# The opening of a two-block transformer kernel: other queues and another order for the first loads, sums and products

**Trace summary.** The page is one execution under the profiler, slowest core; times in us unless marked ns, Lnnn a source line. Parts: engine busy times, 40 slices in busy tenths (PEclk is TensorE's granted clock), DMA queues, the critical chain, the costliest instruction groups (busy, mean ns, idle before and its releaser), DMA issues.

```text
span 1607.1 us, 19314 instructions
## 1 busy us (share of the span) xinstructions
PE 1596.4 (99%) x7785; PEld 1343.6 (84%) x7785; DVE 849.0 (53%) x1050; ACT 502.5 (31%) x589; POOL 119.9 (7%) x106
## 2 busy tenths in 40 slices
PE   9999999999999999999999999999999999999998
PEld 7888888888888888888888888888988888888887
DVE  5898764664433344584454444346456544444444
ACT  4554375522222233442222223221323222222222
POOL 0100000020000000000000003135006000000000
PEclk9999999999999999999999999999999999999999
DMA  9544511222222123322222223342212322222332
GB/s 388 193 156 159 208 53 53 80 79 96 87 104 104 66 89 98 116 79 105 99 84 104 91 73 105 98 146 103 80 53 79 105 104 94 89 104 69 95 100 77
DMA packets 30647, 171.35 MB, mean 107 GB/s; under 512 B 3200, under 2 KB 5504, under 8 KB 17152
## 3 DMA queue, kind: packets, MB, share of 16 engines
q1 hardware_dynamic: 26240, 153.80, 27.4%
q0 software_dynamic: 4352, 16.78, 3.1%
HBM read 168.47 MB, written 2.10 MB: 106 GB/s over the span
## 4 chain that ended last, share of the span: by engine, by line
PE 99%; issue 0%; DVE 0%; POOL 0%; ACT 0%; POOLq 0%; DVEq 0%
PE bank L515 98%; PE bank L814 0%; PE bank L870 0%; POOL root L420 0%; PE bank L738 0%; PE bank L1143 0%; DVE y_ffn L2534 0%; ACT tmp L1500 0%; POOLq L123 0%; DVE qd L2111 0%; DVE kd L2111 0%; DVE tmp L2091 0%; DVE y_ffn L2532 0%; ACT mod_rows L1289 0%; DVEq L123 0%
## 5 line engine op out<-in xcount | busy, mean ns | idle before, releaser
L515 PE MATMUL bank<-a_hi,w_all 128*128 128x512 f32 x2490 | 764.7, 390 | 0.0
L515 PEld LDWEIGHTS bank<-a_hi,w_all 128*128 128x128 f32 x2490 | 466.5, 188 | 98.8 <-issue 2.5
L1712 DVE TENSOR_TENSOR w_all<-w_raw,w_all 128x2048 fp32r<-128x2048 f32 x140 | 323.3, 2309 | 360.5 <-ACT w_all L1265 360.3
L515 PE MATMUL bank<-a_lo,w_all 128*128 128x512 f32 x1245 | 477.1, 389 | 0.0
L1265 ACT ACTIVATE w_all<-w_raw 128x2048 fp32r<-128x2048 f32 x142 | 271.7, 1913 | 562.7 <-PE bank L515 562.7
L515 PE MATMUL bank<-g_hi,w_all 128*128 128x512 f32 (+1 forms) x1088 | 331.9, 386 | 0.0
L515 PEld LDWEIGHTS bank<-a_lo,w_all 128*128 128x128 f32 x1245 | 233.7, 188 | 48.8 <-issue 0.5
L515 PEld LDWEIGHTS bank<-g_hi,w_all 128*128 128x128 f32 x1088 | 203.9, 189 | 41.2
L515 PE MATMUL bank<-g_lo,w_all 128*128 128x512 f32 (+1 forms) x544 | 210.2, 386 | 0.0
L515 PEld LDWEIGHTS bank<-g_lo,w_all 128*128 128x128 f32 x544 | 102.5, 188 | 20.6
L515 PE MATMUL bank<-w_all,a_hi 128*128 128x512 f32 (+1 forms) x384 | 108.9, 359 | 0.0
(11 more groups left out here) (289 smaller groups left out, 1339.3 us busy)
## 6 DMA issues: line engine op xcount, KB each, us to landing
w_raw<-in_ffn_in SPq DMA_DIRECT2D x66, 1024.0 KB, 4.8
w_raw<-in_ffn_out SPq DMA_DIRECT2D x24, 768.0 KB, 4.2
mod_raw<-in_mod POOLq DMA_DIRECT2D x16, 1024.0 KB, 5.6
w_raw<-in_ffn_out SPq DMA_DIRECT2D x24, 640.0 KB, 3.9
w_raw<-in_gla_in SPq DMA_DIRECT2D x10, 1024.0 KB, 5.1
w_raw<-in_mix_in SPq DMA_DIRECT2D x10, 1024.0 KB, 4.7
mod_w<-in_mod SPq DMA_DIRECT2D x8, 1024.0 KB, 18.4
w_raw<-in_gla_out SPq DMA_DIRECT2D x4, 1024.0 KB, 4.7
```

The lines of the kernel that those rows point to most:

```text
L515: return pe.matmul(out, lhs, rhs, start=first, stop=last, skip_group_check=True)
L1712: V.tensor_tensor(flat(w_lo[s]), flat(w_raw[s]), flat(w_hi[s]).bitcast(F32), ALU.subtract).then_inc(lo_done[s], 1)
```

**Timings so far.**

| | before |
|---|---|
| time, median of 3 runs | 1610.55 us (1607.83 to 1611.48) |
| span of the profiled execution, first to last instruction | 1607.1 us |
| mean granted TensorE clock | 0.997 |
| TensorE matmul busy | 1596.4 us, 99% of the span |
| VectorE / ScalarE / GpSimd busy | 849.0 / 502.5 / 119.9 us |
| moved by DMA | 171.35 MB, mean 107 GB/s |

**Reference program.**

```python
def rms_norm(x, g):
    return x * lax.rsqrt(jnp.mean(x * x, axis=-1, keepdims=True) + EPS) * g

def modulate(h, shift, scale):
    return h * (1.0 + scale) + shift

silu_c  = jax.nn.silu(c)                       # (1, 1024)
mod_l   = (silu_c @ mod_w + mod_b).reshape(1, 6, 1, 1024)
h_lat   = modulate(rms_norm(lat, norm_g[0]), mod_l[:, 0], mod_l[:, 1])
h_ctx   = modulate(rms_norm(cx,  norm_g[0]), mod_c[:, 0], mod_c[:, 1])
z       = h_lat @ w_in                         # keys, queries, values, gates: 1024 -> 3104
...
```

**Change tried.** Four parts. (1) x's pairs 0 and 1 are loaded from SyncE's queue and pairs 2 and 3 from ScalarE's. (2) The first pair's modulation weights are issued ahead of the first half unit of product weights. (3) x's squares go into four buffers; VectorE adds the two chunks of each of the first three pairs, TensorE sums each pair as it comes and the last two chunks singly, all into one PSUM bank, with sums 64 columns wide instead of one; the fillers ahead of it go from 36 to 14 and 3 single ones. (4) The first products move ahead of the second pair's lines, and that pair's columns move behind the second unit's first products. The context's sums keep their scheme with a function of their own.

```diff
--- before.py
+++ after.py
@@ -71,6 +71,9 @@
 
 
 AHEAD = (3, 4, 5)
+
+
+SUM_W = 64
 
 
 class Counts:
@@ -268,13 +271,14 @@
         x_loaded = [sem(f"x_loaded{i}") for i in range(4)]
         rank_loaded, consts_loaded = sem("rank_weights_loaded"), sem("constants_loaded")
         mix_loaded, stored = sem("mix_constants_loaded"), sem("out_stored")
-        const_set, silu_c_done, mods_done = sem("constants_set"), sem("silu_c_done"), sem("modulation_done")
+        const_set, mods_done = sem("constants_set"), sem("modulation_done")
 
 
         sq_streamed = sem("square_streamed")
 
         y_gained, y_terms, y_mixed = sem("y_gained"), sem("y_terms_summed"), sem("y_times_x_done")
         streamed_sum = sem("streamed_square_summed")
+        x_summed = sem("x_squares_summed")
         var_done, root_done, diag_done = sem("mean_square_done"), sem("inverse_root_done"), sem("diagonal_done")
         y_squared, sum_step = sem("y_squared"), sem("square_sum_step")
         y_scaled, x_added = sem("y_scaled"), sem("x_added")
@@ -344,7 +348,7 @@
                 for n in (p, 4 + p):
                     sp.dma_start(flat(mod_w[n]), a["mod01"][n]).then_inc(mod_w_loaded[n], 16)
 
-            for i in range(4):
+            for i in range(2):
                 sp.dma_start(xT[:, 2 * i:2 * i + 2], a["x_fm"][:, 2 * i:2 * i + 2]).then_inc(x_loaded[i], 16)
             sp.dma_start(cols[:], a["cols"]).then_inc(cols_loaded, 16)
             sp.dma_start(ident[:], a["ident"]).then_inc(consts_loaded, 16)
@@ -356,8 +360,8 @@
                     cnt.expect(hi_done[s])
                     cnt.expect(lo_done[s])
 
+            load_mods(0)
             load_half(0, 0)
-            load_mods(0)
             load_half(1, 0)
             load_mods(1)
             load_half(0, 1)
@@ -571,10 +575,11 @@
                     if between is not None and order.index((k, c)) == KD - 1:
                         between()
 
-            def token_sums(b, col0, src, n, first, last):
+            def token_sums(b, col0, src, n, first, last, w=1):
 
                 for j in range(n // P):
-                    m = mm(bank[b][:, col0 + j:col0 + j + 1], src[:, j * P:(j + 1) * P], ones[:, 0:1], first and j == 0, last)
+                    c = (col0 + j) * w
+                    m = mm(bank[b][:, c:c + w], src[:, j * P:(j + 1) * P], ones[:, 0:w], first and j == 0, last)
                 return m
 
             def broadcast(b, n, diag, says=roots_ready):
@@ -640,9 +645,14 @@
                             m.then_inc(ready[b], 1)
                             filled[b] = True
 
-            keep_busy(7, 36)
-            pe.wait_ge(streamed_sum, KD)
-            token_sums(6, 0, sq_sum, T, True, True).then_inc(sums_ready, 1)
+            keep_busy(7, 14)
+            for p in range(3):
+                keep_busy(7, 1)
+                pe.wait_ge(streamed_sum, p + 1)
+                token_sums(6, 0, tmp[2 * (p % 2)], T, p == 0, False, SUM_W).then_inc(x_summed, 1)
+            for c in range(CPU):
+                pe.wait_ge(sq_streamed, KD - 1 + c)
+                token_sums(6, 0, tmp[2 + c], T, False, c == 1, SUM_W).then_inc((x_summed, sums_ready)[c], 1)
             keep_busy(7, 5)
             first_roots(6, PAIRS, 1)
             pe.wait_ge(mod_consts, 2)
@@ -650,14 +660,15 @@
             pe.wait_ge(mod_consts, 5)
             mod_columns(0)
             keep_busy(5, 8)
-            mod_lines(1, (0,))
             pe.wait_ge(lo_done[0], cnt.next(lo_done[0]))
             k_part(0, (0,))
+            mod_lines(1, (0,))
+            k_part(0, (1,))
             mod_lines(1, (1,))
-            k_part(0, (1,))
+            pe.wait_ge(lo_done[1], cnt.next(lo_done[1]))
+            k_part(1, (0,))
             mod_columns(1)
-            pe.wait_ge(lo_done[1], cnt.next(lo_done[1]))
-            k_part(1, (0, 1))
+            k_part(1, (1,))
             mod_lines(2, (0,))
             k_part(0, (2,))
             mod_lines(2, (1,))
@@ -671,7 +682,7 @@
             mod_columns(3)
             k_part(0, (5,))
             k_part(1, (4, 5))
-            pe.wait_ge(streamed_sum, 2 * KD)
+            pe.wait_ge(streamed_sum, 3 + KD)
             token_sums(5, 0, dec_k[1], TC, True, True).then_inc(sums_ready, 1)
             k_part(0, (6,))
             k_part(1, (6,))
@@ -1257,6 +1268,8 @@
         @block.scalar
         def _(act):
             cnt = Counts(act)
+            for i in (2, 3):
+                act.dma_start(xT[:, 2 * i:2 * i + 2], a["x_fm"][:, 2 * i:2 * i + 2]).then_inc(x_loaded[i], 16)
             nc.scalar.preload_act_table_set("silu_and_others")
 
             def split_hi(s):
@@ -1264,15 +1277,24 @@
                 act.wait_ge(raw_loaded[s], cnt.next(raw_loaded[s], 16))
                 nc.scalar.activation(flat(w_hi[s]), flat(w_raw[s]), ACT.Copy).then_inc(hi_done[s], 1)
 
-            def stream_squares(src, n, chunks, pair=0):
+            def x_squares():
+
+                for m in range(KD):
+                    p, c = m // CPU, m % CPU
+                    if c == 0:
+                        act.wait_ge(x_loaded[p], 16)
+                        if p >= 2:
+                            act.wait_ge(x_summed, p - 1)
+                    nc.scalar.activation(tmp[2 * (p % 2) + c][:], xT[:, m], ACT.Square).then_inc(sq_streamed, 1)
+
+                cnt.expect(streamed_sum, 3)
+
+            def context_squares(chunks):
+
                 for m in chunks:
-                    if n == T and m % 2 == 0:
-                        act.wait_ge(x_loaded[m // 2], 16)
                     if m >= 2:
                         act.wait_ge(streamed_sum, cnt.next(streamed_sum))
-                    nc.scalar.activation(tmp[pair + m % 2][:, 0:n], src[:, m], ACT.Square).then_inc(sq_streamed, 1)
-                if KD - 1 in chunks:
-                    cnt.expect(streamed_sum, 2)
+                    nc.scalar.activation(tmp[2 + m % 2][:, 0:TC], cT[:, m], ACT.Square).then_inc(sq_streamed, 1)
 
             def norm_his(dst, n, shift, chunks=range(KD), src=(tmp[0], tmp[1])):
 
@@ -1298,9 +1320,10 @@
                 act.wait_ge(loaded, cnt.next(loaded, 16))
                 nc.scalar.activation(flat(w_hi[s])[:, w], flat(w_raw[s])[:, w], ACT.Copy).then_inc(hi_done[s], 1)
 
-            stream_squares(xT, T, range(KD))
+            x_squares()
             act.wait_ge(cols_loaded, 16)
-            nc.scalar.activation(flat(sc), col("c", 0, 2 * KD), ACT.Silu).then_inc(silu_c_done, 1)
+            nc.scalar.activation(flat(sc), col("c", 0, 2 * KD), ACT.Silu).then_inc(act_step, 1)
+            cnt.expect(act_step)
             half_hi(0, 0)
             copy_rows(0)
             half_hi(1, 0)
@@ -1312,10 +1335,10 @@
             copy_rows(2)
             first_his(2)
             act.wait_ge(c_loaded, 16)
-            act.wait_ge(streamed_sum, cnt.now(streamed_sum))
-            stream_squares(cT, TC, range(4), 2)
+            act.wait_ge(sums_ready, 1)
+            context_squares(range(4))
             copy_rows(3)
-            stream_squares(cT, TC, range(4, KD), 2)
+            context_squares(range(4, KD))
             first_his(3)
             act.wait_ge(rank_loaded, 16)
             nc.scalar.activation(flat(wr_hi), small_raw[:, 0], ACT.Copy).then_inc(rank_hi, 1)
@@ -1733,10 +1756,15 @@
                             V.scalar_tensor_tensor(total, w, x, total, ALU.mult, ALU.add).then_inc(done, 1)
                         cnt.expect(done)
 
-            def mean_square(b, n, width, c0=0):
+            def summed(b, c0=0, n=PAIRS):
+
+                return bank[b][:].rearrange("p (t w) -> p t w", w=SUM_W)[:, c0:c0 + n, 0]
+
+            def mean_square(b, n, width, c0=0, wide=False):
 
                 dve.wait_ge(sums_ready, cnt.next(sums_ready))
-                V.tensor_scalar(col4[:, c0:c0 + n], bank[b][:, 0:n], 1.0 / width, EPS, ALU.mult, ALU.add).then_inc(var_done, 1)
+                sums = summed(b) if wide else bank[b][:, 0:n]
+                V.tensor_scalar(col4[:, c0:c0 + n], sums, 1.0 / width, EPS, ALU.mult, ALU.add).then_inc(var_done, 1)
 
             def diagonal(dst, n, c0=0):
                 V.tensor_tensor(dst[:, 0:n * P].rearrange("p (t q) -> p t q", q=P), spread(ident[:], 1, [P, n, P]),
@@ -1776,21 +1804,30 @@
             V.memset(ones[:], 1.0).then_inc(const_set, 1)
 
             V.memset(flat(sc_wide), 0.0).then_inc(mod_consts, 1)
-            def stream_sums(dst, n, pair=0):
-
-                V.memset(dst[:, 0:n], 0.0).then_inc(dve_step, 1)
+            def add_x_squares():
+
+                for p in range(3):
+                    dve.wait_ge(sq_streamed, CPU * (p + 1))
+                    x, y = tmp[2 * (p % 2)], tmp[2 * (p % 2) + 1]
+                    V.tensor_tensor(x[:], x[:], y[:], ALU.add).then_inc(streamed_sum, 1)
+                    cnt.expect(streamed_sum)
+                cnt.expect(sq_streamed, KD)
+
+            def context_sums(dst):
+
+                V.memset(dst[:, 0:TC], 0.0).then_inc(dve_step, 1)
```

(10 more changed lines are left out.)

**Predicted.** TensorE was taken as the bound from the first products on. About 1 us saved at the add, some 0.7 us mostly given back, and 0.5 us lost were summed to 1 us earlier: 1609.4 us, range 1606.3 to 1612.0.

**Effect.** New time over old: 1.0026, so close to no change.

The change made the kernel slower, by a quarter of a per cent. In five runs each, the kernel before took 1609.57 us (1607.83 to 1611.48) and the changed one 1614.57 us (1613.33 to 1617.52): a ratio of 1.0026, 95% interval 1.0015 to 1.0038, so 2.4 to 6.1 us. The profiled executions span 1607.1 and 1612.8 us.

The account below looks back on a forecast made before the run.

Parts of the forecast that it names:

- the price of the second queue: While x arrives: two queues share the same 365 GB/s, giving back most of some 0.7 us saved in ScalarE's waits.
- x's pair 1 may come later over two queues: Loads of x: pair 1 may land later than before, giving back most of some 0.7 us.
- the 0.7 us of ScalarE's waits: Squares of x: ScalarE's 0.22 us waits between pairs go, some 0.7 us in all.
- TensorE could be slow with 14 fillers for 36 and pauses: Lines and first products: slow TensorE, opening grows by 4 us, time about 1614 us; slower kernel given 0.06.
- the last add on VectorE goes: After the last squares: they feed TensorE directly, so the VectorE add and its wait, about 1 us, go.
- the added sums cost 0.5 us: Sums of squares on TensorE: eight of 64 columns where it had four of one, perhaps 0.5 us back.
- modulation weights 1.2 us sooner allow the gain: Ahead of the modulation lines: weights land about 1.2 us sooner, allowing the 1 us gain and little more.
- the new order only moves the same matmuls: Products and lines: same matmuls moved, filling waits of 0.4 us or so, delaying the second pair's columns by as much.

**Why the prediction was wrong.**

It forecast 1 us earlier; the opening (up to the first product of the low-rank weights) ended 6.81 us later and the kernel took 5.0 us more. The main cause is x on two queues: its pair 1, the second that is needed, was there only at 9.32 us, and the pauses that this left TensorE, with only 17 fillers to cover them, took its granted clock from 1.00 to 0.50 from about 11 to 20 us. With x back on one queue and everything else of the change kept, the opening ended at 54.26 us instead of 60.48, which is 6.22 of the 6.81 us, and the kernel took 1610.98 us against 1610.39 of the kernel before, not resolved. The other way round, with x on two queues as the only change, the opening ended 5.00 us later and the kernel took 1614.02 us against 1610.39.

Three steps between kernels make up the 6.81 us: filling the pauses with fillers, x as late as ever, brought 60.48 to 56.62 us (the clock, 3.86 us, and 1612.89 us against 1610.39 in the time); x back on one queue brought 54.26 us (the lateness itself, 2.36 us, with the clock at 1.00 in both); and the last 0.59 us to the 53.67 us of the kernel before are the new order of products and lines.

The step that failed is the price of the second queue: at most 0.7 us, and no tie to TensorE's clock, which stood beside it as an event of its own. Step by step:

- **That x's pair 1 may come later over two queues and give back most of the 0.7 us of ScalarE's waits: right sign, far too small, and cut off from what hangs on it.** DMA was already full, at a share of 0.95 from 3 to 6 us with one queue (365 GB/s) and 0.97 with two (326 GB/s). Two queues only changed who shares it. On one queue the pairs came in the order in which they are needed, 4.1 us after issue for the first and 6.7 us for the last. On two, pair 0 took 5.5 us and pair 1 8.1 us, while pair 2, which is not needed until pair 1 is squared, was there at 0.75 + 5.7 = 6.5 us. The last load ended 0.8 us later (9.6 against 8.8 us), but the squares, which go in the order 0, 1, 2, 3, ended 3.6 us later, the last pair after 1.80 us more of waiting for TensorE, slow by then, to free a buffer. The Trainium skill, page "DMA: Bandwidth & Descriptors", section "Issuing engines are not separate DMA queues", says that DMAs of several issuing engines run on the same 16 DMA engines and interleave; this trace agrees, as pair 2 from ScalarE's queue lands between pairs 0 and 1 from SyncE's (6.3, 6.5 and 9.3 us) and the rate does not rise.
- **That TensorE could be slow with 14 fillers for 36 and pauses, so that the opening grows by 4 us and the time is about 1614 us: this came, and I gave a slower kernel a chance of 0.06.** I had weighed it as a separate accident. It follows from the late pair: with x on one queue and the same few fillers, TensorE's pauses were at most 0.51 us between sums and the clock held. The clock's part was 3.86 us for my 4, a price that I had not worked out; and that the time came so near to 1614 us is in part luck, since the opening lost 6.81 us. The Trainium skill, page "TensorE: Matmul & The Clock Gate", Part 1, gives the two levels as 1.2 GHz (half rate) and 2.4 GHz; the trace comes near to that ratio, as ten filler records take 2.44 us at 0.50 and 1.36 us at 1.00.
- **That the last add on VectorE goes, about 1 us, and the added sums cost 0.5 us: the two cancelled.** The add and the wait for it, 1.17 us before (from the last square's end at 10.92 us to the sums at 12.09), did go. But with x on one queue 24 records of sums, 2.89 us, stood where eight had taken 0.95 us, because the third pair's sums came behind its own add, at 10.16 us, and so ran on into those of the last two chunks. The last square ended at 10.62 us and the sums at 13.05 us, 2.4 us behind it; before, 10.92 and 13.04 us, 2.1 us. ScalarE's waits did not go either: 0.83 us before (0.38, 0.23 and 0.22), 0.74 us of waiting for TensorE now. The sum was also off as written: 1 us, plus 0.7 us of which most is given back, less 0.5 us, leaves 0.5 to 0.85 us and not 1; nothing in the outcome hangs on that.
- **That modulation weights 1.2 us sooner allow the gain: idle.** With x on one queue the lines started at 15.62 us against 15.61, since the sums had not come sooner.
- **That the new order only moves the same matmuls: it costs 0.59 us.** Before, the second pair's first line had filled TensorE's wait for the first normed chunk, from 21.20 to 22.20 us. With the new order and x on one queue, TensorE waits there for ScalarE's copy of that chunk, the first products start at 21.64 us, 0.56 us earlier, and the line, 1.0 us, is still to be done: 0.4 us of loss. The other 0.2 us come where products and lines now alternate; why was not tried.

Not settled: from the first low-rank product to the end the profiled execution of the changed kernel was 1.1 us shorter than that of before. It shows one low-clock stretch fewer near 690 us, but that this is all of the 1.1 us was not tried, nor why such stretches come and go. And each kernel has one trace. The moment at which the first fillers speed up lies between 4.5 and 7 us in these traces, so the moment of the fall may differ between executions too; that the clock falls in every execution of the changed kernel, and holds in every one with fillers in the pauses, is not shown. The times bear it out for the former, as all five of its runs (from 1613.33 us) were slower than all five of the kernel before beside them (up to 1611.48 us).

**What to carry to other kernels.**

When one queue already keeps the DMA engines full, a second queue buys no bandwidth and reorders the arrivals: look at when the second tile that is needed lands, not at when the last one does. A pause of TensorE in a warm-up has two prices, the pause (2.36 us here, with the clock held) and the clock behind it (3.86 us), so a change that makes an input later and removes filler work at the same time has to be costed as one. And a matmul moved into an earlier place gains only if the work that it pushes back had not been filling a wait.

**What the runs showed of the hardware.**

- In the changed kernel the granted clock fell to 0.50 at about 10.6 us (0.64 in the half microsecond from 10.5, 0.50 in the next), although TensorE had until then paused only for 0.60 us before the first sum and for about 1 us of the 1.66 us before the second. It rose again at about 20.9 us, with TensorE busy without a pause since 11.27 us. It held with pauses of 1.23 and 0.41 us in the run with fillers between the sums, and fell at 14.5 us with two queues alone, just behind a pause of 3.37 us that ended at 14.29, and at 9.3 us with 14 fillers alone, in a pause of 5.09 us.
- The profile's clock column reads 1.00 ahead of the first fall even where TensorE is slow: the first 30 filler records of the changed kernel took 0.22 us each, as at 0.50. They speed up, from 4 or 5 in a half microsecond to 6 or 7, at about 7 us in the kernel before and at about 4.5 us in the one with two queues alone.
- With x over two queues DMA moved 326, 333 and 305 GB/s from 3 to 6 us (the changed kernel, the one with fillers in its pauses, two queues alone), and 365, 352, 371 and 366 GB/s in the four kernels with x on one queue.
- Matmuls of 128x128 float32 weights cost by the record, not by the column, at these widths: 24 records of 64 columns took 2.79 us at clock 1.00 and 5.22 us at 0.50, so 0.12 and 0.22 us each; ten of 128 columns took 1.33 us, and eight of one column 0.95 us.
